# A two-layer hybrid decoder step: the first block's state-space tables rebuilt, attention ahead of the states, and the next layer's tables spread over the first FFN

### What is the reference?

```python
z = rmsnorm(x) @ w_in            # q (8 heads x 64), k, v (2 x 64), u (512), gate logits (2 x 1024)
attn = windowed attention of q, k, v: rmsnorm on q and k, keys 0 <= t-s <= 128,
       scores - slope[head] * distance, a learned sink logit per head
# S5 branch: 32 groups of 16 channels, 64 complex states each
step = exp(log_step); mag = exp(lam_re*step)
ar, ai = mag*cos(lam_im*step), mag*sin(lam_im*step)
cr, ci = ((ar-1, ai) / (lam_re, lam_im))          # complex division
bb = (cr + i ci) * (b_re + i b_im)
h[t] = (ar + i ai) * h[t-1] + bb @ u[t];   y = Re(C h) + d_skip * u
ssm = gelu(y);  ssm = ssm * sigmoid(ssm @ w_glu + b_glu)
mixed = sigmoid(g_attn) * (attn @ w_attn_o) + sigmoid(g_ssm) * (ssm @ w_ssm_o)
x = x + mixed @ w_out
h = relu(rmsnorm(x) @ w_up);  x = x + (h*h) @ w_down
```

### What does the change do?

- **Transfers.** SP no longer waits at the start. The order is now parameters of the tables, parameters, a ramp 1 to 128 (`c_iota`), block 0's X, biases, a 128 x 256 table of distances in place of the 1 MB bias, the tables' inputs, the identity on a semaphore of its own, and block 1's X. Then the u transfers of block 0, the five weight copies, and only then the X of blocks 2 and 3. POOL waits for the second of the four pieces of X before it queues weights, five of them.
- **Masks.** EB is made by eight exponentials of the distances, one for each head, with -slope as scale.
- **Phases.** The angle of a^4 in turns is reduced by adding and subtracting 12582912.0 (`ROUND`), multiplied by the ramp, reduced again, and ACT takes sine and, by way of the absolute value, cosine (`tables_phases`). POOL's doubling is gone; POOL sets the BX tables to zero once the phases are read.
- **B and C tables** are made on 16 channels (`products`, `spread`), two 64-partition halves written apart into zeroed tables. A copy of C in the old form (`CD`) is loaded for the lag table.
- **Order in block 0 of layer 0.** DVE puts a B step behind each `qk_norm` and a C step into each of the first four heads, and the first state group into the last three. PE starts the heads right behind V; the lag table stands behind heads 0 and 1, the transposes behind heads 2 and 3, the states' inputs behind heads 4 and 5. ACT copies TM, BM and MAGT.
- **Layer 1's tables** are cut into smaller pieces over units 7 to 21 of the first FFN; TM and MAGT are copied by ACT.

DVE in block 0 of layer 0, before: the end of the C tables, the lag table's sign, MAGT, the norms of K and Q, TM, and the first state group (`CM`, `TM`, `MAGT` tables; `a_KT`, `a_R` K and Q).

The diff, cut to its core:

```diff
@@ sp_program
+            sp.dma_start(out=TS[:, 0:3, :], in_=tab_p[0]...).then_inc(tab_in, 16)
             sp.dma_start(out=par[:], in_=c_par[:, :]).then_inc(par_in, 16)
+            sp.dma_start(out=IOTA, in_=c_iota[:, :]).then_inc(iota_in, 16)
...
-            sp.dma_start(out=ident[:], in_=c_ident[:, :]).then_inc(par_in, 16)
-            for i in range(4):
-                sp.wait_ge(x0_in[i], 16)
+            sp.dma_start(out=DIST, in_=c_dist[:, :]).then_inc(dist_in, 16)
@@ act_program
+            def tables_phases(l):
+                f, a = BXS[l][0], BXS[l][1]
+                w.wait_ge(tab_step, tab_mark["PHF", l])
+                act.activation(out=PH[:, 1, :, :], in_=f[:, :, :], func=AF.Sin, scale=TWO_PI).then_inc(ph_step, 1)
+                act.activation(out=TS[:, 25, :], in_=f[:, :, 127], func=AF.Sin, scale=TWO_PI).then_inc(ph_step, 1)
+                act.activation(out=a[:, :, :], in_=f[:, :, :], func=AF.Abs).then_inc(ph_step, 1)
+                w.wait_ge(ph_step, 5 * l + 3)
+                act.activation(out=PH[:, 0, :, :], in_=a[:, :, :], func=AF.Sin, scale=-TWO_PI, bias=math.pi / 2).then_inc(ph_step, 1)
+                act.activation(out=TS[:, 24, :], in_=a[:, :, 127], func=AF.Sin, scale=-TWO_PI, bias=math.pi / 2).then_inc(ph_step, 1)
...
+                    if first and h == 2:
+                        tables_tm(l, slice(0, 5))
+                    if first and h == 3:
+                        tables_tm(l, slice(5, 10))
+                        for gi in range(4):
+                            tables_bm(0, gi)
+                    if first and h == 4:
+                        for gi in range(4):
+                            tables_bm(1, gi)
+                    if first and h in (6, 7):
+                        states(g, h - 6)
...
+                if first:
+                    gelu(512)
+                    gelu(512)
@@ dve_program
+                S_(T4, ANG[:, 0, :], 4.0 / TWO_PI, ALU.mult)
+                whole(T2_, T4)
+                T_(T4, T4, T2_, ALU.subtract)
+                T_(turns[:, :, :], bc_mid(IOTA, 16), bc_last(T4, 128), ALU.mult)
+                whole(near[:, :, :], turns[:, :, :])
+                yield
+                T_(turns[:, :, :], turns[:, :, :], near[:, :, :], ALU.subtract, ("PHF", l))
...
+            def products(pair, ar, ai):
+                ar2 = ar.unsqueeze(1).unsqueeze(3).to_broadcast([128, 2, 16, 16])
+                tt(q1, pair, ar2, ALU.mult)
+                tt(q2[:, 0], pair[:, 1], bc_last(ai, 16), ALU.mult)
+                then(tt(q2[:, 1], pair[:, 0], bc_last(ai, 16), ALU.mult))
+            def spread(c, out, o):
+                for gl in range(2):
+                    rows = slice(64 * gl, 64 * gl + 64)
+                    op = tt(out[rows, :, 16 * gl:16 * gl + 16], q1[rows, c], q2[rows, c], o)
+                return op
...
+                if first:
+                    tables = itertools.chain(tables_b(l), tables_c(l))
                     for x in range(len(units)):
                         qk_norm(l, b, x)
-                    for _ in tables_t(l):
-                        pass
-                    step(l, b, 0, 7)
+                        next(tables)
...
-                    if x == 6:
+                    if 7 <= x < 13:
                         next(work["angles"])
-                    if x == 7:
+                    if x == 13:
                         work["b"] = tables_b(l)
-                    if 7 <= x < 15:
+                        work["c"] = tables_c(l)
+                    if 13 <= x < 17:
                         next(work["b"])
+                    if 17 <= x < 22:
+                        next(work["c"])
@@ pool_program
-            def phases(l):
...
+            def zero_bx(l):
+                w.wait_ge(ph_step, 5 * (l + 1))
+                for c in range(2):
+                    pool.memset(BXS[l][c][:, :, :], 0.0).then_inc(bx_zero, 1)
...
-            load(6)
+            w.wait_ge(x0_in[1], 16)
+            load(5)
```

More of the change, by code:

```diff
@@ L26 @@
 GELU_SCALE = 1.5957691216057308
+ROUND = 12582912.0
+SLOPES = [2.0 ** -(t // 2 + 4 * (t % 2) + 1) for t in range(8)]
 P_G1, P_G2, P_BG, P_QKG, P_ESK, P_ESX, P_DSK, P_BGL, P_END = 0, 16, 32, 64, 68, 76, 84, 116, 124
@@ L840, in block @@
                 stat(len(units) - 1)
-                if b == 0 and l == 0:
-                    for c in range(2):
-                        for gi in range(4):
-                            turn_bx(l, c, gi)
-                    lag_table(l, 0)
-                    lag_table(l, 1)
-                    ssm_x(b, 0)
-                    ssm_x(b, 1)
+                first = b == 0 and l == 0
                 Wo = None
@@ L876, in block @@
                         ssm_y(0)
-                    if i == 1:
+                    if first and i == 2:
+                        ssm_x(b, 2)
+                    if i == (3 if first else 1):
                         ssm_y(1)
-                    if i == 4:
+                    if i == (5 if first else 4):
                         ssm_x(b, 3)
-                    if i == 7:
+                    if i == 7 and not first:
                         ssm_y(2)
@@ L891, in block @@
                         dense((b, "ao", i, si), [(cols(Wo, i, k, 4), R2[:, k, o:o + wd]) for k in range(4)], wd, "mixa", mixa_done)
+                    if first and i == 3:
+                        ssm_y(2)
                 if b < 3:
@@ L1121, in block @@
                 root(len(units) - 1)
-                if b == 0 and l == 0:
-                    for c in range(2):
-                        for gi in range(4):
-                            tables_bm(c, gi)
-                    states(g, 0)
-                    states(g, 1)
+                first = b == 0 and l == 0
                 def exps(h):
@@ L1157, in block @@
                         denominators(h // 2 - 1)
-                    if h == 4:
+                    if h == 4 and not first:
                         states(g, 2)
+                    if first and h == 2:
[5 more added lines that the diff above has]
+                    if first and h == 4:
+                        for gi in range(4):
+                            tables_bm(1, gi)
+                    if first and h in (6, 7):
+                        states(g, h - 6)
                 denominators(3)
@@ L1463, in tables_magt @@
-            def tables_magt():
-                C_(MAGT[:, :, :], bc_last(MAG4, 128))
+                products(pair, CR, CI)
+                tt(pair[:, 0], q1[:, 0], q2[:, 0], ALU.subtract)
+                T_(pair[:, 1], q1[:, 1], q2[:, 1], ALU.add)
+                for c in range(2):
+                    for gl in range(2):
+                        rows = slice(64 * gl, 64 * gl + 64)
+                        op = dve.tensor_copy(out=bx(c, 3)[rows, :, 16 * gl:16 * gl + 16], in_=pair[rows, c])
@@ L1672, in filler @@
                         norm(lambda k: XNS[(b + 1) % 2][:, k, 0:width_of(b + 1)], b + 1, P_G1 + 8 * l, [h])
-                    if b == 0 or b == 3:
+                    if first:
+                        next(tables, None)
+                        if h == 4:
+                            tables_scan(l)
+                        if h > 4:
+                            step(l, b, 0, 2)
+                    elif b == 0 or b == 3:
                         step(l, b, 1)
@@ L1692, in block @@
                     tt(Pn, Pn, EBn[:, :], ALU.mult).then_inc(seb_done, 1)
+                if first:
+                    step(l, b, 0, 7)
+                    gelu_head(l, 0)
                 step(l, b, 1, 7)
@@ L1695, in block @@
                     w.wait_ge(vf_out, 32 * (l + 1))
-                gelu_head(l, 0)
+                if not first:
+                    gelu_head(l, 0)
                 gelu_head(l, 1)
@@ L2007, in pool_program @@
                 pool.memset(VTO[:, 1:5, 1, 0:64], 1.0).then_inc(pool_up, 1)
+                if l == 0:
+                    zero_bx(l)
                 load_to(l, 0, "ga0")
-                if l == 0:
-                    for _ in phases(l):
-                        pass
                 turn_u(0)
@@ L2016, in pool_program @@
                 ffn(l)
-        for l_ in range(L):
-            tab_mark["ph", l_] = (l_ + 1) * (2 + 6 * 8 + 4)
         dve_program(nc.vector)
```

316 lines of the change are left out of this document (143 added, 173 removed).

### What did one profiled run look like?

The page is one execution under the profiler, slowest core; times in us unless marked ns, Lnnn a source line. Parts: engine busy times, 40 slices in busy tenths (PEclk is TensorE's granted clock), DMA queues, the critical chain, the costliest instruction groups (busy, mean ns, idle before and its releaser), DMA issues.

```text
span 2245.8 us, 33883 instructions; the slowest of 8 cores (2227.9 to 2245.8 us)
## 1 busy us (share of the span) xinstructions
PE 1850.3 (82%) x10878; PEld 1018.8 (45%) x10878; DVE 1208.2 (54%) x2249; ACT 694.2 (31%) x1185; POOL 699.5 (31%) x959
## 2 busy tenths in 40 slices
PE   0358788877666889999998788888776789999998
PEld 0144344444542445555555344444454245555554
DVE  2948485855532456573444868685553244444444
ACT  1224444443223211111224545444422321111111
POOL 2700414150222236743332040415022223333332
PEclk9758899998888999999999799999888899999999
DMA  8433744343350215644312243433335022211214
GB/s 207 131 76 76 177 133 132 96 113 92 91 107 25 38 20 75 95 77 78 54 38 67 66 131 103 140 97 107 101 92 104 8 38 37 35 35 34 33 37 155
DMA packets 82890, 188.19 MB, mean 84 GB/s; under 512 B 32544, under 2 KB 35360, under 8 KB 82528
## 3 DMA queue, kind: packets, MB, share of 16 engines
q0 software_dynamic: 43568, 143.85, 29.1%
q1 hardware_dynamic: 39152, 42.18, 6.1%
HBM read 214.96 MB, written 36.73 MB: 112 GB/s over the span
## 4 chain that ended last, share of the span: by engine, by line
PE 61%; DVE 16%; issue 7%; ACT 6%; DMA 4%; POOL 2%; SPq 2%; POOLq 1%; DVEq 0%; ACTq 0%
PE PS L628 54%; DVE a_R L1311 2%; DVE a_Ma L1311 2%; DVE b_XN L1314 1%; DVE XN L1314 1%; DMA ident<-c_ident 1%; ACT SQ L1019 1%; DMA a_UY<-a_UP 1%; PE PS L638 1%; POOLq L490 1%; POOL a_GA L1965 1%; PE PS L737 1%; DVE a_Xc L1514 1%; ACT a_Xc L1013 1%; DVE a_Mb L1311 1%
## 5 line engine op out<-in xcount | busy, mean ns | idle before, releaser
L1311 DVE TENSOR_TENSOR X<-X,PS 128x512 f32<-128x512 f32 (+2 forms) x720 | 425.0, 594 | 488.0 <-PE PS L628 479.0
L628 PE MATMUL PS<-XN,wr 128*128 128x512 bf16 (+2 forms) x2512 | 515.6, 362 | 101.5 <-DVE XN L1314 35.9
L628 PE MATMUL PS<-b_H,wr 128*128 128x512 bf16 (+1 forms) x2560 | 485.1, 348 | 38.1 <-DVE X L1311 36.4
L1985 POOL TENSOR_TENSOR b_H<-b_R 128x512 bf16<-128x512 bf16 (+1 forms) x320 | 293.3, 920 | 637.7 <-ACT b_R L1253 636.6
L1253 ACT ACTIVATE b_R<-PS 128x512 bf16<-128x512 f32 (+1 forms) x320 | 167.2, 523 | 798.0 <-PE PS L628 778.2
L628 PEld LDWEIGHTS PS<-XN,wr 128*128 128x128 bf16 x2512 | 249.9, 101 | 332.3 <-issue 127.1
L628 PE MATMUL PS<-b_XN,wr 128*128 128x288 bf16 (+1 forms) x2048 | 362.4, 335 | 14.7 <-DVE b_XN L1314 14.7
L628 PEld LDWEIGHTS PS<-b_H,wr 128*128 128x128 bf16 x2560 | 249.9, 99 | 260.3 <-issue 59.8
L628 PEld LDWEIGHTS PS<-b_XN,wr 128*128 128x128 bf16 x2048 | 201.4, 98 | 167.1 <-issue 21.3
L1874 POOL DMA_DIRECT2D wr<-wab x154 | 83.2, 542 | 505.9 <-PE PS L628 420.7
L628 PE MATMUL PS<-a_GA,wr 128*128 128x512 bf16 (+2 forms) x640 | 132.2, 360 | 4.6 <-POOL a_GA L1965 4.6
(11 more groups left out here) (206 smaller groups left out, 1894.5 us busy)
## 6 DMA issues: line engine op xcount, KB each, us to landing
wr<-wab POOLq DMA_DIRECT2D x154, 512.0 KB, 4.2
wr<-wf POOLq DMA_DIRECT2D x64, 512.0 KB, 7.2
wr<-wa POOLq DMA_DIRECT2D x22, 512.0 KB, 9.5
wab<-wr SPq DMA_DIRECT2D x22, 512.0 KB, 8.9
wab<-wa POOLq DMA_DIRECT2D x22, 512.0 KB, 6.7
yt<-X SPq DMA_DIRECT2D x3, 2048.0 KB, 7.7
X<-xt SPq DMA_DIRECT2D x2, 2048.0 KB, 19.4
X<-xt SPq DMA_DIRECT2D x1, 2304.0 KB, 30.4
```

The lines of the kernel that those rows point to most:

```text
L628: mm = pe.matmul(out, lhsT=lh, rhs=rh, start=(i == 0), stop=(i == m))
L1311: return dve.tensor_tensor(out=out, in0=a, in1=b, op=o)
L1985: pool.tensor_tensor(out=B["H%d" % (x % 2)][:, j, 0:wd], in0=R[:, 0:wd], in1=R[:, 0:wd], op=ALU.mult).then_inc(hf_done, 1)
```

### How long did it take before?

| | us |
|---|---|
| median of 3 runs (lowest to highest) | 2245.98 (2244.58 to 2248.62) |
| the profiled execution, slowest core (its own time) | 2245.8 |
| spans of the 8 cores in it | 2227.9 to 2245.8 |
| PE busy | 1850.3 (82%) |
| DVE busy | 1208.2 (54%) |
| ACT busy | 694.2 (31%) |
| POOL busy | 699.5 (31%) |
| mixing part of layer 0, to the first sums of its FFN | 0 to about 683 |
| FFN part of layer 0 | about 683 to 1208 |

### What was expected?

The first block was taken as the weak place: a 34 us start without compute, then serial table work on DVE. 2245.8 less 34.5 up to M2 and 10 in the FFN gave 2201 us, range 2170 to 2226.

### What happened to the run time?

Run time went down by 1.7%.

The changed kernel takes 2214.24 us (median of four runs) against 2247.3 us of the kernel before on the same chip; the ratio is 0.9834, 95% interval 0.9808 to 0.986. Measured once more, in the rounds of the last experiments (e12), it is 0.9821 (0.976 to 0.9882). Ratios here leave out executions in which one die ran at a lower clock than the other, as one of these four did (2315.91 us), so they are to be read rather than the medians. The profiled execution of the changed kernel took 2208.0 us, its longest core 2206.9; before, 2245.8.

What follows compares the result with a forecast made beforehand.

Steps and rivals of the forecast that it cites:

- three signs of being wrong: ACT not waiting for block 2's X; M1 to M2 under 87 or over 112 us; the FFN stall staying.
- Start: Run's beginning: X's second half landed at 16 us, root done at 20, u copied at 40, SP free at 45.
- rival D: Start: X's second half takes turns with four weight chunks, lands at 26 instead of 16; time 2211; chance 0.10.
- The late transfer: Block 2's X, issued behind u transfers and five weight copies, lands at 70 us (60 to 80) with ACT waiting.
- rival B: First block: block 2's X is not last, first mask product at 70.5, 21 us earlier; time 2180; chance 0.17.
- Rival C: First block becomes DMA bound; glu chunk and u transfers take twice as long, 19 us back; time 2220; chance 0.17.
- M1: Block 0's first mask product: forecast at 92 us against 163.12 before, 71 us earlier.
- M1 to M2: Block 0, first mask to last gelu product: 63.3 us before, 36.5 more forecast, bounds 24 and 49 more.
- C steps: DVE's four table steps in block 0's first four heads: charged 12.0 us in the stretch M1 to M2.
- M2: Block 0's last gelu product done: forecast at 192 us against 226.4 before, 34.5 us gained.
- The FFN: First feed-forward: PE stalls of 9.64 and 1.36 us go, 1 us charged at unit 7; net 10 gained, bounds 3 and 11.
- The lock of the shared port: FFN unit 7: DVE's piece waits for some of POOL's squares, 2 to 4 us more stall, inside the FFN's bound.

Runs made afterwards that it cites:

- e12: The changed kernel itself once more, unaltered, on the same chip in the rounds of the last experiments; ratio 0.9821 to the kernel before.
- e2: Changed kernel with block 2's X issued on SyncE ahead of the five weight copies; ratio 0.9747 to the kernel before.
- e1: Changed kernel with ScalarE's waits for X of blocks 2 and 3 moved to their first readers; ratio 0.9742 to the kernel before.
- e10: Changed kernel with all B steps, sign flips and C steps ahead of the norms on VectorE; ratio 0.977 to the kernel before.
- e8: Changed kernel with layer 0's lag table left out but for one of its 32 sums (wrong numbers); ratio 0.9796 to the kernel before.
- e7: Changed kernel with block 0's first two gelu sigmoids behind gate rows 4 and 6 instead of all eight; ratio 0.9824 to the kernel before.
- e9: Changed kernel with tables ahead of attention, ScalarE's X waits at their readers, two gelu sigmoids earlier, block 2's X ahead of the weight copies; ratio 0.9624.
- e4: Changed kernel with layer 1's four pieces of powers and factors behind one feed-forward unit instead of four; ratio 0.9862 to the kernel before.

### Why was the prediction right, and where it was not?

The forecast of 2201 and its range hold the measured time (2208.0 for the profiled execution, 2214.24 the median, 2208.7 by the ratio), with 0.94 on faster, and none of its three signs of being wrong came. The total is closer than its terms: on the profiled core the first block gave 9.6 us less than forecast and the FFN 2.9 more (9.0 less and 6.2 more by medians over the cores). That these two misses oppose each other is luck.

- **Start: right as to what matters.** Root done at 20.3 (20 said), u's last copy done at 37.9 (40), SP free at 43.4 (45). X's second half was there at 14.5, the last piece issued by 3.9 and landed 10.6 us later (16 said), so rival D (26) is out. Misses without effect: the distances were there before 20.9, not at 27, and the phases ended at 30.7 instead of 37.5. DVE's norm ended at 28.1, not 26, as twelve small table products stood ahead of it, and u's matmuls at 37.2.
- **The late transfer: right.** X of block 2 landed at 71.2 (70 said) and ScalarE waited for it. Its place behind the copies is what e2 confirms; the rate in the sum, 300 GB/s, is not (235 from 34 to 71 us, row below), so part of this agreement is luck. e1 and e2 show its price: 15 to 17 us. That is rival B's consequence (21) with its premise wrong: the copies did hold X back. Rival C's mechanism shows in part, since the engines are 98% busy there; but the doubled transfer behind M2 that was its price is not there (8.90 us), and e2, with the same bytes in another order, shows that the order decided.

```profile
34.00:71.00 37.00, 11.72 (x39) 3.87 (x37) 0.56 (x4) 8.04 (x12) 6.35 (x12) 0.70 0.98 235
```

- **M1: 95.3 for 92.** K's norm came at 76.87 (75), the first B step took 3.5 us and the others 3.2 (3.6 and 3.0).
- **M1 to M2: 106 for 100, two terms mis-sized.** C steps: 12.0 charged, 2.0 paid (e10); the working had waits of 13 us and steps of 12 in the same place and took both nearly in full. Lag table with its copies: 12 charged; the matmuls alone cost 12.4 (e8), because they ran at half clock, 14.06 us for the 10.74 that the row of before gave. The gelu order cost 4.1 for 4 (e7). Of the 42.6 us by which the stretch grew, e8's 12.4, e7's 4.1 and e10's 2.0 are measured apart; the other 24 (copies of TM and BM, scan pieces, later state products) are not separated. (The stretch's bounds, 24 and 49, each stand 3.5 us above the terms that the prediction names for them, 20.5 and 45.5.) e9 takes 20.1 off in all.
- **M2: 201.5 for 192**, so 24.9 us gained instead of 34.5. This is the step that failed, 3.3 of it in M1 and 6.2 in the stretch. If the terms add, the stretch's C steps were charged 10 us too much, and the lag table, the copies and the scan pieces together 16 too little (20.5 charged, 36.5 measured, 12.4 of them the lag table's matmuls).
- **The FFN: 12.9 on this core, above the bound of 11, and 16.2 on the median of cores, for 10.** The two stalls that the prediction named went, and at unit 7 there is 0.96 us of waiting (1 charged). What the term lacked are PE's other waits for X. Before there were seven (4.96, 4.80, 9.64, 1.12, 2.00, 1.36 and 2.92 us on this core), of which the earlier trace rows show two; after there are again seven, of 3.44, 4.08, 0.96, 1.33, 0.22, 0.22 and 2.92. Slower matmuls behind a stall are real (e4), but on this core they add nothing to the gain.
- **The lock of the shared port.** DVE's product of 2048 columns in the FFN took 2.29 us beside GpSimd's squares, as it does alone at 10.93 us; the squares paid: four of 288 columns in 5.66 us, where such a one takes 0.746 on average. The Trainium skill (SBUF — State Buffer, Who interferes with whom) says that the order of issue decides which of the two is blocked. DVE's product began 0.08 us before the squares, so the trace agrees. The 2 to 4 us of stall did not follow: PE's longest wait for X there is 0.96 us. The rows, from DVE's order and from GpSimd's:

```profile
792.94 2.29 DVE L1369 TENSOR_TENSOR b_BX<-H,TS 128x2048 f32<-128x2048 f32 x1
```

```profile
793.02 5.66 POOL L2016 TENSOR_TENSOR b_H<-b_R 128x288 bf16<-128x288 bf16 x4 [6.70 <-ACT b_R L1303]
```

### What carries over to other kernels?

When a long wait at the head of a kernel is removed, look at once for waits that the program asks for ahead of their reader: they were hidden and now set the pace (a wait of 19 us here, 16.6 us of the span, for two moved lines). Do not add an engine's work to its waits in the same stretch; work that fits in a wait costs little, and moving it away tells how much (12 charged, 2 paid). Before a stall is priced, list all waits of its kind in the stretch, and not the longest alone (seven here, two counted). Take a matmul's price at the granted clock of the place it goes to, not of the place it came from: the same 64 cost 7.3, 10.7 or 14.1 us.

### What did the runs show of the hardware?

- A stall of PE lowers its granted clock also behind the stall: 0.60 in the stall of 9.64 us, then 0.77 for 5 us; in e4 0.75 in the stretch of the 6.16 us stall and 0.81 for the next 5.
- The lower level does not need a long idle time: in e10 the granted clock was 1.00 from 86.0 to 90.8 us, where PE was busy 1.79 of 4.80 us with no gap over 1.3 us, and 0.50 from 92.7 on.
- Transfers that share the engines delay each other: 512 KB pieces of X land a median 7.6 us after issue when the weights are issued behind the second of them, 24.5 with the weights beside them; issuing the fourth and fifth weight chunk at 34.4 us instead of by 13.4 took ScalarE's wait for block 1's X (7.07 us in e9's profiled core) away altogether.
- Small float32 matmuls follow the clock nearly in full: 3.65 us for 32 at 1.00, 7.03 at 0.50. PE's weight loads are busy nearly all the time in them (3.58 of 3.60 us, 6.97 of 7.00).
